# Banded attention: the mask added by TensorE, scores a block ahead

## The edit

The mask table and the identity are copied to fp32r. TensorE writes the mask into each score bank (identity times mask, broadcast over two heads) and accumulates the scores on it; maxima and exponentials read PSUM. Scores of block b+2 are issued at the end of block b. The second memory tile of each block is taken out by ScalarE instead of VectorE. VectorE takes the first memory tile ahead of the rotary step. In the two plain stages with a norm the sum of the third chunk comes after the second tile.

```diff
             def plain(stage, pair0, pairs, feed, norm=None):
                 tile(stage, pair0, 0, 0, feed=feed)
                 if norm:
-                    sum_squares(norm, CH, 2 * KT)
+                    sum_squares(norm, CH[:2], 2 * KT)
                 tile(stage, pair0, 1, NC)
+                if norm:
+                    sum_chunk(norm, CH, 2, 2 * KT)
...
-            def scores(b):
+            def scores(b, mask):
 
                 pe.wait_ge(rope_done, b + 1)
-                pe.wait_ge(sc_taken, b + 1)
+                if not (isinstance(b, int) and b == 0):
+                    pe.wait_ge(exp_done, b)
+                for a in range(NH // 2):
+                    pe.matmul(ps[:, a, :], ident_r[:, :],
+                              masks_r[:, mask, :].unsqueeze(1).to_broadcast([P, 2, 2 * WIN]), start=True, stop=False)
...
-                                    start=True, stop=True)
+                                    start=False, stop=(g % 2 == 1))
...
             def block_step(b, s, more=True, rot=True):
 
-                if more:
-                    scores(b + 1)
                 pe.wait_ge(p_done, b + 1)
...
                 weigh(b, 1).then_inc(pv_mm, 1)
+                if rot:
+                    scores(b + 2, 1 + s)
                 if more:
                     turn_v(b + 1)
...
             rotate(0)
-            scores(0)
+            pe.wait_ge(tab_r, 2)
+            scores(0, 0)
             rotate(1)
             pe.wait_ge(rot_ev, 2)
             turn_v(0)
+            scores(1, 2)
...
-                    act.activation(s_m[s][:, h, :], s_m[s][:, h, :], ACT.Exp, bias=st8[:, 1, h:h + 1],
-                                   scale=HD ** -0.5, accum_out=st8[:, 4, h:h + 1])
+                    act.activation(s_m[s][:, h, :], ps[:, h // 2, (h % 2) * 256:(h % 2) * 256 + 256], ACT.Exp,
+                                   bias=st8[:, 1, h:h + 1], scale=HD ** -0.5, accum_out=st8[:, 4, h:h + 1])
...
+            def take_memory(b, s):
+                act.wait_ge(mem_mm, b * 2 + 2)
...
+                act.activation(to, ps[:, 7, 256:512], ACT.Copy).then_inc(kv_ev, 1)
...
                 if more:
                     exps(b + 1, 1 - s)
+                take_memory(b, s)
+                if more:
                     take_v(b + 1, 1 - s)
...
+            act.activation(ident_r[:, :], ident[:, :], ACT.Copy).then_inc(tab_r, 1)
+            act.wait_ge(swa_tab, 16)
+            act.activation(masks_r[:, :, :], masks[:, :, :], ACT.Copy).then_inc(tab_r, 1)
...
-            def add_mask(b, s, mask):
                 dve.wait_ge(sc_mm, b + 1)
-                dve.tensor_tensor(s_m[s][:, :, :], ps[:, 0:4, :].rearrange("p a (h w) -> p (a h) w", w=2 * WIN),
-                                  over(mask, NH, 2 * WIN), ALU.add).then_inc(sc_taken, 1)
...
-                add_mask(b + 1, 1 - s, masks[:, 2 - s, :])
                 if rot:
                     rope_read(b + 2)
                 maxima(b + 1, 1 - s, steps)
+                take_memory(b, s)
                 if rot:
                     rope(b + 2, s, steps)
                 stage_v(b + 1)
-                for j in range(2):
-                    take_memory(b, s, j)
                 probabilities(b + 1, 1 - s, steps)
```

More of the change, by code:

```diff
@@ L206, in build @@
         memn_lo = here("memn_lo", [P, KT, NM], F32R)
+        masks_r = here("masks_r", [P, 3, 2 * WIN], F32R)
+        ident_r = here("ident_r", [P, P], F32R)
         SA0 = P0 + IN_T * ROW
@@ L297, in build @@
         rope_done = sem("rope_done")
-        sc_mm, sc_taken = sem("sc_mm"), sem("sc_taken")
+        sc_mm, tab_r = sem("sc_mm"), sem("tab_r")
         nmax_done, exp_done, p_done = sem("nmax_done"), sem("exp_done"), sem("p_done")
@@ L859, in sample_scores @@
                 pe.wait_ge(s_rope, 1)
-                pe.wait_ge(sc_taken, NB + 1)
+                pe.wait_ge(exp_done, NB)
                 for b in range(NS):
@@ L906, in _ @@
             pe.wait_ge(x_tab, 16)
+            pe.wait_ge(kv_ev, 2 * NB + 1)
             pe.wait_ge(g_ev["cq"], 6 + NC * KT)
@@ L1125, in take_v @@
                 act.activation(v_n[s][:, :], ps[:, 7, WIN:2 * WIN], ACT.Copy).then_inc(vt_ev, 1)
+            def take_memory(b, s):
+                act.wait_ge(mem_mm, b * 2 + 2)
+                if s == 0:
+                    to = mem_kT[:, bass.ds(b + 1, 1), :].squeeze(1)
+                else:
+                    to = mem_v[:, 1, bass.ds(b * P - P, 2 * P)]
+                act.activation(to, ps[:, 7, 256:512], ACT.Copy).then_inc(kv_ev, 1)
             def block_step(b, s, more=True):
@@ L1134, in block_step @@
                     exps(b + 1, 1 - s)
+                take_memory(b, s)
+                if more:
                     take_v(b + 1, 1 - s)
+            act.wait_ge(rope_tab, 64)
+            act.activation(ident_r[:, :], ident[:, :], ACT.Copy).then_inc(tab_r, 1)
+            act.wait_ge(swa_tab, 16)
+            act.activation(masks_r[:, :, :], masks[:, :, :], ACT.Copy).then_inc(tab_r, 1)
             act.sem_inc(pt_ev, 1)
@@ L1182, in _ @@
                     hi_parts("cat", cat_tile, "g_cat", chunks=[c + 1], tiles=range(LT))
+            act.wait_ge(kv_ev, 2 * NB + 1)
             act.dma_start(t_out["mem_k"], mem_kT[:, :, :]).then_inc(stored, 16)
@@ L1555, in _ @@
             own.done(dve.tensor_scalar(st8[:, 7, :], c_("sink", 0, NH), HD ** 0.5, None, ALU.mult))
-            dve.sem_inc(sc_taken, 1)
             dve.sem_inc(o_ev, 1)
@@ L1583, in rope, with maxima @@
                 dve.tensor_tensor(k_r[:, s, :], k_r[:, s, :], rot_k[:, :], ALU.add).then_inc(rope_done, 1)
-            def add_mask(b, s, mask):
+            def maxima(b, s, steps):
                 dve.wait_ge(sc_mm, b + 1)
-                dve.tensor_tensor(s_m[s][:, :, :], ps[:, 0:4, :].rearrange("p a (h w) -> p (a h) w", w=2 * WIN),
-                                  over(mask, NH, 2 * WIN), ALU.add).then_inc(sc_taken, 1)
-            def maxima(b, s, steps):
-                dve.wait_ge(sc_taken, b + 2)
-                steps.done(dve.tensor_reduce(st8[:, 0, :], s_m[s][:, :, :], AX_X, ALU.max))
+                steps.done(dve.tensor_reduce(st8[:, 0, :], ps[:, 0:4, :].rearrange("p a (h w) -> p (a h) w", w=2 * WIN),
+                                             AX_X, ALU.max))
                 steps.done(dve.tensor_tensor(st8[:, 0, :], st8[:, 0, :], st8[:, 7, :], ALU.max))
@@ L1611, in _, with take_memory @@
             ROPE_STEPS, SWA_STEPS = 1, 5
-            def take_memory(b, s, j):
-                dve.wait_ge(mem_mm, b * 2 + j + 1)
+            def take_memory(b, s):
+                dve.wait_ge(mem_mm, b * 2 + 1)
                 if s == 0:
-                    to = mem_kT[:, bass.ds(b + j, 1), :].squeeze(1)
+                    to = mem_kT[:, bass.ds(b, 1), :].squeeze(1)
                 else:
-                    to = mem_v[:, j, bass.ds(b * P - P, 2 * P)]
+                    to = mem_v[:, 0, bass.ds(b * P - P, 2 * P)]
                 take_out(to, ps[:, 7, 256:512]).then_inc(kv_ev, 1)
@@ L1645, in _ @@
             stage_v(0)
-            dve.wait_ge(swa_tab, 16)
-            add_mask(0, 0, masks[:, 0, :])
             maxima(0, 0, first)
@@ L1669, in _ @@
             dve.tensor_tensor(ks_r[:, :], ks_r[:, :], rot_k[:, 0:TS], ALU.add).then_inc(s_rope, 1)
-            take_memory(NB - 1, 1, 0)
+            take_memory(NB - 1, 1)
             own.done(dve.tensor_scalar(st8[:, 7, 0:4], c_("sink_s", 0, 4), HD ** 0.5, None, ALU.mult))
@@ L1679, in _ @@
             dve.tensor_tensor(st8[:, 2, 0:4], st8[:, 1, 0:4], c_("sink_s", 0, 4), ALU.add).then_inc(s_nmax, 1)
-            take_memory(NB - 1, 1, 1)
             dve.wait_ge(s_exp, 1)
```

## The computation

```python
x = x + 0.5 * swiglu(rmsnorm(x, p['g_ffn1']), ...)
h = rmsnorm(x, p['g_mix']); proj = h @ p['w_in']        # u, gate, q, k, v
...
# swa_prompt: 8 blocks of 128 queries against the block before and their own
s = jnp.einsum('nbqkgd,nbskd->nbkgqs', qb, kk) * (HEAD_DIM ** -0.5)
mask = within[None] & ((blk > 0) | (j[None] >= WINDOW))
p = sink_softmax(s, mask, sink)
o = jnp.einsum('nbkgqs,nbskd->nbqkgd', p, vv)
...
x = x + jnp.concatenate([lru_out, attn_out], axis=-1) @ p['w_out']
x = x + cross_attend(rmsnorm(x, p['g_xattn']), mk, mv, p['w_cq'], p['w_co'])
# mk, mv = rmsnorm(mem) @ w_ck, rmsnorm(mem) @ w_cv     (memory tiles)
```

## The kernel as it stood

| | |
|---|---|
| time, median of 3 | 2483.28 us (2482.21 to 2483.57) |
| the profiled execution's own time | 2480.83 us |
| span of the profile, mean granted TensorE clock | 2479.0 us, 0.973 |
| TensorE busy | 2333.8 us (94%) |
| VectorE, GpSimd, ScalarE busy | 1431.7, 1029.9, 444.1 us |
| mask addition (L1587), 8 times | 2278 ns each |
| maxima (L1592), 8 times | 2273 ns each |
| probability multiply (L1601), 8 times | 2647 ns each |

### Its profile

One profiled execution on the slowest core, in us unless ns is written; L12 is line 12 of the kernel. 1 busy time (PEld: TensorE's weight loads), 2 busy tenths in 40 slices (PEclk: granted clock), 3 DMA queues, 4 the chain that ended last, 5 costly groups with the idle time before them and its releaser, 6 DMA issues.

```text
span 2479.0 us, 35690 instructions
## 1 busy us (share of the span) xinstructions
PE 2333.8 (94%) x13994; PEld 2070.5 (84%) x13994; DVE 1431.7 (58%) x1864; ACT 444.1 (18%) x908; POOL 1029.9 (42%) x717
## 2 busy tenths in 40 slices
PE   6999999999999999688789989999999999999997
PEld 5899998999998887556578977889998999999896
DVE  7755555655555775876454324447655655565564
ACT  5111100110110416233322013231000000000002
POOL 2543443434433164546635430344434434344333
PEclk9999999999999999899889999999999999999998
DMA  4111101111010010201211134011011110110102
GB/s 142 69 40 45 47 20 51 51 51 51 34 42 26 26 43 26 97 28 58 71 55 48 34 137 170 26 59 69 21 47 51 51 51 35 50 40 28 68 0 74
DMA packets 40285, 131.89 MB, mean 53 GB/s; under 512 B 5799, under 2 KB 11047, under 8 KB 37799
## 3 DMA queue, kind: packets, MB, share of 16 engines
q1 hardware_dynamic: 37280, 127.80, 14.8%
q10 hardware_dynamic: 2951, 3.35, 0.4%
HBM read 123.33 MB, written 7.81 MB: 53 GB/s over the span
## 4 chain that ended last, share of the span: by engine, by line
PE 85%; DVE 6%; POOL 5%; ACT 3%; issue 1%; DMA 1%; POOLq 0%; SPq 0%; DVEq 0%; ACTq 0%
PE ps L552 27%; PE ps L554 26%; PE ps L553 26%; POOL w_hi L452 2%; POOL w_lo L453 1%; PE ps L961 1%; PE ps L914 1%; DVE act_lo L1315 1%; DVE rstd L1302 1%; DVE mem_raw L1544 1%; PE ps L737 1%; PE ps L578 0%; ACT sq L1003 0%; DVE y L1825 0%; ACT act_hi L1018 0%
## 5 line engine op out<-in xcount | busy, mean ns | idle before, releaser
L552 PE MATMUL ps<-act_hi,w_hi 128*128 128x288 f32 (+1 forms) x1968 | 658.0, 334 | 48.0 <-DVE act_lo L1315 34.8
L553 PE MATMUL ps<-act_lo,w_hi 128*128 128x288 f32 (+1 forms) x1968 | 653.1, 332 | 0.0
L554 PE MATMUL ps<-act_hi,w_lo 128*128 128x288 f32 (+1 forms) x1968 | 652.6, 332 | 0.0
L552 PEld LDWEIGHTS ps<-act_hi,w_hi 128*128 128x128 f32 x1968 | 377.5, 192 | 81.9 <-issue 38.6
L553 PEld LDWEIGHTS ps<-act_lo,w_hi 128*128 128x128 f32 x1968 | 377.6, 192 | 29.6
L554 PEld LDWEIGHTS ps<-act_hi,w_lo 128*128 128x128 f32 x1968 | 377.0, 192 | 29.1
L452 POOL TENSOR_TENSOR w_hi<-w_raw,ones 128x256 fp32r<-128x256 f32 x216 | 193.9, 898 | 472.2 <-PE ps L554 440.0
L1358 DVE SCALAR_TENSOR_TENSOR x<-ps,x 128x288 f32<-128x288 f32 (+1 forms) x504 | 263.6, 533 | 188.0 <-PE ps L554 172.8
L552 PE MATMUL ps<-hid_hi,dn_hi 128*128 128x288 f32 (+1 forms) x1056 | 348.7, 330 | 3.6 <-issue 3.6
L554 PE MATMUL ps<-hid_hi,dn_lo 128*128 128x288 f32 (+1 forms) x1056 | 347.7, 329 | 0.0
L553 PE MATMUL ps<-hid_lo,dn_hi 128*128 128x288 f32 (+1 forms) x1056 | 347.7, 329 | 0.0
(11 more groups left out here) (244 smaller groups left out, 2934.3 us busy)
## 6 DMA issues: line engine op xcount, KB each, us to landing
w_raw<-in_w_ffn SPq DMA_DIRECT2D x66, 512.0 KB, 3.7
w_raw<-in_w_plain SPq DMA_DIRECT2D x54, 512.0 KB, 3.6
ff_raw_up<-in_w_ffn SPq DMA_DIRECT2D x44, 512.0 KB, 4.4
ff_raw_down<-in_w_ffn SPq DMA_DIRECT2D x22, 512.0 KB, 6.4
ck_T<-in_ck SPq DMA_DIRECT2D x8, 1024.0 KB, 7.7
cv_n<-in_cv SPq DMA_DIRECT2D x8, 1024.0 KB, 4.9
x<-in_x SPq DMA_DIRECT2D x2, 1152.0 KB, 11.0
x<-in_x SPq DMA_DIRECT2D x1, 2048.0 KB, 12.0
```

The costliest lines, as they stand in the source:

```text
L552: pe.matmul(out, wh, ah, start=(first and n == 0), stop=False)
L553: pe.matmul(out, wh, al, start=False, stop=False)
L554: ins = pe.matmul(out, wl, ah, start=False, stop=end)
```

## Expected

GpSimd's weight splits were taken to set the pace in the banded attention. Blocks -3.5, entry +1, norm sums +8.4, clock +2 and attention end +5.6 sum to +13.5 us, rounded down: 2495 us, range 2486 to 2503.

## Measured

Slower: a run takes 0.62% more time than it did.

The changed kernel took 2497.78 us (median of 4, 2495.76 to 2499.68) beside 2482.74 us before in the same measurement: ratio 1.0062, 95% interval 1.0044 to 1.0079, 15 us slower. The profiled execution took 2497.81 us, with a span of 2496.0 us and a mean granted clock of 0.970. The profiled pair differs by 17.0 us of span.

A forecast was written before the change was run, and what follows sets the result against it.

The forecast's parts named there:

- The norm sums: Input projection and cross query: the late third sum stalls TensorE at tile three, +4.2 us a stage, +8.4; clock +2 us.
- further stall of 1.1 us at the second bank: Tile three of both stages: its second bank comes free only after a further 3.34 us reciprocal, 1.1 us of stall.
- The end of the attention: ScalarE takes the last memory tile before four stores (3.6 us) and sample exponentials (1.8 us): +5.6 us, on the chain.
- The attention blocks: Odd blocks' probability multiply falls into GpSimd's wait, 2 us in each of three pairs, partly given back: -3.5 us in all.
- the 1 us to be given back: Even blocks: first memory tile comes later, behind scores and four mask matmuls, giving back about 1 us.
- The forecast's way to a faster kernel: Attention loop: slower tile takes hidden, TensorE at full clock in the odd tile, 4 us a pair, about 2476 us; faster 0.06.
- Its removal brings nothing directly: Banded attention: VectorE's mask addition (2.27 us a block) is off GpSimd's path and reads PSUM, so no direct gain.
- The entry: Attention's start: 2.3 us of the first addition go, but the second scores wait for the first exponentials: +1 us.

## Review

### Why the prediction was right, and where it was off

The forecast was slower, 2495 us with a range of 2486 to 2503; 2497.78 us was measured, beside 2482.74 before. The main cause of the loss is the order of the norm sums: with the third sum alone put back ahead of the second output tile the kernel took 2480.49 us. The second cause is the last memory tile, which ScalarE now takes: with that take alone given back to VectorE it took 2486.79 us. With both undone it took 2476.35 us, 21.4 less than the changed kernel. The two overlap, so the sums account for 10.4 to 17.3 of these 21.4 us and the take for 4.1 to 11.0, depending on which is undone first.

**The norm sums, forecast 8.4 us and 2 us of clock: mechanism right, size close.** The change puts the third chunk's sum of squares behind the second output tile in two stages. VectorE takes all three sums in order before its first reciprocal, so it idled 11.75 us and TensorE then found no free bank at tile three. With the sums alone put back the ratio to before was 0.9994; with the sum left late and VectorE allowed to take chunks one and two first the kernel took 2479.87 us (0.9993). The second run shows the mechanism: a late sum costs nothing, waiting for it in order does. The forecast had 3.6 us from the end of tile two to the next matmul; it was 3.55 (855.72 to 859.27), 2.9 of it idle. The forecast's further stall of 1.1 us at the second bank did not come: the take of that bank ended at 863.2, and TensorE, at half pace from 860.6 to 863.7, reached it at 864.07. The half pace cost about 1.4 us in each of the two stages (13 matmuls started 0.24 us apart instead of 0.13), where the forecast had 2 us for both. So the stages lost 4.7 us each by their tiles, clock included, beside 5.2 forecast with the clock: a stall too large and a clock too small, which nearly cancel. A further 2.2 us came in the recurrent section behind the projection, where the granted clock of one 4 us stretch was 0.57 after the change and 1.00 before; the forecast had no term for it.

**The end of the attention, forecast 5.6 us: right in mechanism, short by 1.4.** ScalarE took over the last memory tile, and its four stores and the sample's exponentials queued behind it. From the fifth restart of GpSimd (its first weight split after a wait for TensorE to free the slots) to the norm the stretch was 7.0 us longer. The chain lost 4.6 us up to the sample's multiply and not 5.6, since the first store was issued beside the take and not behind it, and the four took 3.4 us. A term was missing: behind the multiply 2.4 us more were lost, where TensorE did the sample's small matmuls at a granted clock of 0.50. With that one take back on VectorE the time was 2486.79 us (1.0018), and this stretch was 6.4 us shorter.

**The attention blocks, forecast -3.5 us: mechanism right, size too small.** They gained 6.3 us between the first and the fifth restart of GpSimd. With sums and last take both undone the kernel was faster than before (2476.35 us, 0.9976). The forecast moved the odd blocks' probability multiply out of the way of GpSimd's splits and into its wait, for 2 us in each of three pairs of blocks, and that held: 27.1, 27.0 and 26.3 us of splitting a pair against 29.1, 29.1 and 28.3. The failed term is the 1 us to be given back because even blocks start later: splitting was shorter by the full 2 us in each pair, and GpSimd's three waits were 29.0 us together against 29.5. The sum itself is also loose: three times 2 us less 1 us is -5 if the 1 us is meant once and -3 if it is meant for each pair, and the stated -3.5 is neither. The forecast's way to a faster kernel was that TensorE keeps its full clock in the odd tile, for 4 us a pair. A part of that is there: with both parts undone the granted clock over the three waits was 0.83, 1.00 and 1.00 against 0.76, 0.84 and 1.00 before, and the waits were shorter by 2.0 us in all.

**"Its removal brings nothing directly", said of the mask addition on VectorE: true as worded, but too weak.** The mask addition reads PSUM and did not slow a split, so the forecast left it out of the sum. With a VectorE pass of the same size kept in the kernel that has both parts undone, the time was 2484.51 instead of 2476.35 us; 5.1 us of that lie between the second and the fifth restart, where it pushed the multiply past the restart in two of three pairs. The addition is not on the path; it decides when the instruction that is on the path runs. Delaying the multiply alone, with the mask on TensorE, cost about the same (2485.28 us).

**The entry, forecast +1 us: it was +2.1.** The forecast took off the 2.3 us of the first mask addition and left out that TensorE's mask matmuls for the first block stand in the same chain: they took 2.04 us, and the first maxima began only 0.7 us sooner after the first value block was staged (5.7 us behind it instead of 6.4). The other side was the larger. The second block's mask and score matmuls ran between the first exponentials and the first transposes, 2.04 and 3.79 us, 3 us longer than the VectorE multiply (1073.10 to 1075.39) that the transposes need. These matmuls ran at a granted clock of 0.74 from 1057.5 to 1086, but the same stretch before had 0.73. No run separates the entry. TensorE's timeline after:

```profile
1060.40 2.04 PE L782 MATMUL ps<-masks_r,ident_r 128*128 128x512 f32 x4 [3.96 <-DVE k_r L1608]
...
1072.77 2.04 PE L782 MATMUL ps<-masks_r,ident_r 128*128 128x512 f32 x4 [2.85 <-ACT st L1132]
1074.74 3.79 PE L788 MATMUL ps<-k_r,q_r 64*128 64x256 f32 x16
1078.46 1.30 PE L802 MATMUL ps<-ident,s_m 128*128 128x128 f32 x8
```

The Trainium skill, page "GPSIMD Engine Reference", section "Specifications", says that GpSimd shares its SBUF interfaces with VectorE and contends with VectorE instructions that have two SBUF inputs. The trace agrees: beside the multiply, which reads two SBUF operands, a split took 2.65 to 2.79 us, and beside the mask addition, which reads one from PSUM, 0.73 us, as in the kernel before:

```profile
1103.16 2.27 DVE L1587 TENSOR_TENSOR s_m<-ps,masks 128x2048 f32<-128x2048 f32 x1
1104.00 0.73 POOL L452 TENSOR_TENSOR w_hi<-w_raw,ones 128x256 fp32r<-128x256 f32 x1
```

What stays open: single stretches differ by up to 2 us between these kernels without an instruction of the edit in them (GpSimd's last wait was 9.4 or 10.7 to 10.9 us; the stretch behind the cross query 0.9 us shorter to 2.0 us longer than before). The granted clock differs with them (over that last wait it was 0.84 after the change, from 1207.0 to 1217.9, and 1.00 before, from 1205.5 to 1215.0), but no run set the clock alone, so how much of the 15 us is clock is not shown.

### What to carry to other kernels

When a producer's step is moved back, look at the consumer's order: an in-order engine that collects all parts before it uses the first passes the delay on to everything. When work is handed to an engine that seems idle, check what queues behind its last piece, stores and short chains above all. And when an instruction is taken off an engine beside the critical one, ask which other instruction shifts, and whether that one now meets or misses the engine that sets the pace.

### What the runs showed of the hardware

A pause of 2.9 us of TensorE at tile three was followed by matmuls at half pace: 288-column matmuls started 0.24 us apart from 860.6 us on instead of 0.13, beginning 1.3 us after the engine had resumed at full pace. The cross query shows the same: a pause of 2.9 us up to 1398.5 us, full pace to 1399.8, then half pace to 1403.1. Here the pause cost more than its length, and the fall of the clock came after work had begun again.

A multiply of VectorE from SBUF (2.3 to 2.7 us) held up one GpSimd split for nearly its full length (2.65 to 2.79 instead of 0.73 us), whether it was the second or the third behind the restart; with the multiply over 0.04 us ahead of the restart, no split was held up.
